# Where a column load stands in the SyncE queue: the last eight modulation tiles of a two-block transformer kernel

## The chip, the cores and the metric

One core of a Trainium2 chip runs the whole program. The metric is the time of one execution in microseconds (us), as the median of three runs; a profiled execution of the same program gives the trace that is read below.

## The reference, cut to what matters

Two transformer blocks on x of 512 rows by 1024 columns, in float32. The first block is modulated by a vector c:

```
c_act = silu(c)
mod = c_act @ ada_w + ada_b                 # 6 * 1024 values
sh1, sc1, ga1, sh2, sc2, ga2 = split(mod, 6)
...
h = rmsnorm(x, pre_ffn_g) * (1 + sc2) + sh2
gate, up = split(h @ w_ffn_in, 2)           # d_ff = 2816
y = (silu(gate) * up) @ w_ffn_out
x = x + ga2 * rmsnorm(y, post_ffn_g)
```

The change lies in the feed-forward part of this block, where `ga2` is still being computed. The second block (retention, latent attention, a feed-forward part with a convolution, a last norm) follows and is untouched.

## The kernel before

**Data and stages.** Activations lie transposed, 128 channels by 512 rows to a chunk. A weight matrix is cut into groups of 256 output columns; a stage is the list of a matrix's groups. The feed-forward part is cut into three: `ffn_in0` (8 groups), `ffn_out0` (4), `ffn_in1` (8), `ffn_out1` (4), `ffn_in2` (6), `ffn_out2` (4). Ahead of `ffn_in0` stands `mix_out` (4 groups) and two norms.

**One group.** Float32 precision comes from three matmul passes on rounded operands, so every group of weights takes this way:

1. SyncE (SP) loads 1 MB into `raw[slot]`, one of two slots (`load`, L286).
2. ScalarE (ACT) copies it, rounded, to `w_hi[slot]` (`split_hi`, L691).
3. VectorE (DVE) writes the rest, `raw - w_hi`, to `w_lo[slot]` (`split_lo`, L1203) and raises `w_lo_done`. Now the slot is free.
4. TensorE (PE) does 48 matmuls, three passes by eight chunks by two tiles of 128 columns (L418; L431 for a stage's first group).
5. The group's results are evacuated. In `ffn_in0` ACT writes `act_a = silu(first tile)` (L943), DVE `act_p = act_a * second tile` (L1503), ACT `mid_hi` (L945), DVE `mid_lo` (L1203).

Each engine carries out its own list in order. On ACT and DVE the evacuation of group k begins with `ahead()`, which splits group k+1: so on DVE `split_lo(k+1)` stands in front of `act_p(k)`, and on ACT `split_hi(k+1)` in front of `act_a(k)`.

**The modulation.** `ada_column` (L1275) multiplies a tile of 128 by 1024 weights with the activated c, and sums it to one column of `mod`, then raises `ada_sum`. There are 48 such tiles of 512 KB. The last eight (`ga2`) share a single buffer, `ada_last`. In `ffn_in0`, DVE ends the evacuation of group k with the column of tile k:

```python
mid_low(DC + PART_AT[part] + k, k, act_p[s])
if part == 0:
    dve.wait_ge(ada_last_full[s], 16 * (i + 1))
    ada_column(ada_last, k + ADA_AT[3])
```

**The SP queue.** All loads are issued by SP, in one list written by hand. `load(stage, k, slot)` first waits until `w_lo_done` says that the group two before it is split, that is, that the slot is free. `load_last(k)` (L350) first waits on `ada_sum` until the column of tile k-1 is done (for k = 0: until the 40 columns before are done), as there is one buffer. In the list of before, `load_last(k)` stands behind the load of group k+2; the loads of `ffn_out0`'s first two groups are groups 8 and 9 of this count. A small load of `positions` (L361) and `ffn_out0`'s last two groups follow, and then the other stages in loops of two groups (`stage_loads`).

Of the kernel before, what the change touches and what calls it, by code (L numbers as in the profile page):

```python
# [49 lines left out]
FFN_PARTS = [8, 8, 6]  # L50
# [4 lines left out]
ADA_AT = [ADA_FIRST + ADA_VAL + sum(ADA_MIX[:n]) for n in range(4)]  # L55
# [49 lines left out]
def plan():  # L105
    out, g = {}, 0
    for name, n, kc in STAGES:
        out[name] = Stage(name, n, kc, g)
        g += n
    order = list(out.values())  # L110
    for a, b in zip(order, order[1:]):
        a.next = b
    return out
# [7 lines left out]
def positive(v):  # L121

    return not isinstance(v, int) or v > 0


def build(nc, dram, out):
    st = plan()
# [25 lines left out]
    def at(name, kb, shape, dt=F32):  # L153

        size = int(np.prod(shape[1:])) * 4
        assert kb * 1024 + size <= ROOM, (name, kb, size, ROOM)
        return nc.alloc_sbuf_tensor_at(name, shape, dt, offset=BASE + int(kb * 1024))
# [20 lines left out]
    ada_last = at("ada_last", 69, [P, D])  # L178
# [62 lines left out]
    with ExitStack() as ctx:  # L241
# [10 lines left out]
        ada_last_full = [sem["ada_l0"], sem["ada_l1"]]  # L252
# [25 lines left out]
        @block.sync  # L278
        def _(sp):
            sp.dma_start(small[:, :], dram["small"]).then_inc(sem["in_const"], 16)  # L280
            sp.dma_start(vec[:, :], dram["vec"]).then_inc(sem["in_vec"], 16)
            def load(stage, k, slot):
                g = stage.g0 + k
                if positive(g - 1):
                    sp.wait_ge(sem["w_lo_done"], g - 1)
                sp.dma_start(raw[slot][:, 0:stage.kc, :].rearrange("p k n -> p (k n)"),  # L286
                             dram["w_" + stage.name][bass.ds(k, 1)].rearrange("g p n -> p (g n)")).then_inc(raw_full[slot], 16)

            def stage_loads(stage):
                with sp.Fori(0, stage.n // 2) as i:  # L290
                    for s in range(2):
                        load(stage, 2 * i + s, s)

            def load_first(c):

                for half in range(2):
                    sp.dma_start(ada_first[:, 2 * c + half], dram["ada"][half * DC + c]).then_inc(sem[f"ada_f{c}"], 16)

            def load_tiles(bufs, a, done):

                for r, buf in enumerate(bufs):
                    sp.dma_start(buf[:, :], dram["ada"][a + r]).then_inc(sem[done], 16)

            sp.dma_start(c_row[:, :], dram["c_row"].to_broadcast([P, D])).then_inc(sem["in_c"], 16)
            sp.dma_start(ones[:, :], dram["mats"][:, 5, :]).then_inc(sem["in_ones"], 16)
            load_first(0)
            for part in range(4):
                two = slice(2 * part, 2 * part + 2)
                sp.dma_start(x[:, two, :], dram["x"][:, two, :]).then_inc(sem[f"in_x{part}"], 16)
            load(st["glu"], 0, 0)  # L310
            load_first(1)
            load_first(2)
            load(st["glu"], 1, 1)
            load_first(3)
            load_first(4)
            load(st["glu"], 2, 0)
            load_first(5)
            load_first(6)
            load(st["glu"], 3, 1)
            load_first(7)  # L320
            sp.dma_start(const_raw[:, :, :], dram["mats"][:, 0:5, :]).then_inc(sem["in_round"], 16)
            for t, k in ((ident, 0), (block_mean, 6)):
                sp.dma_start(t[:, :], dram["mats"][:, k, :]).then_inc(sem["in_mats"], 16)
            for k in range(2):
                load(st["qk"], k, k)
            sp.wait_ge(sem["made_lo"], MADE["pre_mix"] + DC)
            sp.wait_ge(sem["rounded"], 1)
            load_tiles(val_bufs, ADA_FIRST, "ada_val")
            for k in range(2, 4):
                load(st["qk"], k, k - 2)  # L330
            for name in ["val", "gate", "att_out"]:
                stage_loads(st[name])
            sp.wait_ge(sem["o_evac"], HEADS)
            load_tiles(mix_bufs[0], ADA_AT[0], "ada_m0")
            stage_loads(st["conv_out"])
            for k in range(2):
                load(st["mix_out"], k, k)
            sp.wait_ge(sem["mid_f"], DC)
            load_tiles(mix_bufs[1], ADA_AT[1], "ada_m1")
            load(st["mix_out"], 2, 0)  # L340
            sp.wait_ge(sem["ada_sum"], ADA_AT[1])
            sp.dma_start(x[:, :, :], dram["x"]).then_inc(sem["x_back"], 16)
            load_tiles(mix_bufs[2][0:2], ADA_AT[2], "ada_m2")
            load(st["mix_out"], 3, 1)
            sp.wait_ge(sem["ada_sum"], ADA_AT[2])
            load_tiles(mix_bufs[2][2:], ADA_AT[2] + 2, "ada_m2")

            def load_last(k):
                sp.wait_ge(sem["ada_sum"], k + ADA_AT[3])
                sp.dma_start(ada_last[:, :], dram["ada"][k + ADA_AT[3]]).then_inc(ada_last_full[k % 2], 16)  # L350

            for k in range(FFN_PARTS[0] + 2):
                if k < FFN_PARTS[0]:
                    load(st["ffn_in0"], k, k % 2)
                else:
                    load(st["ffn_out0"], k - FFN_PARTS[0], k % 2)
                if k >= 2:
                    load_last(k - 2)

            sp.wait_ge(sem["made_lo"], MADE["attn2"])  # L360
            sp.dma_start(pos_i[:, :], dram["positions"].to_broadcast([P, S])).then_inc(sem["in_pos"], 16)  # L361
            for k in range(2, 4):
                load(st["ffn_out0"], k, k % 2)
            for name in ["ffn_in1", "ffn_out1", "ffn_in2", "ffn_out2"]:
                stage_loads(st[name])
            sp.wait_ge(sem["mid_lo_done"], 8 + FC)
            sp.dma_start(lag[:, :], dram["lag"]).then_inc(sem["in_lag"], 16)
            for name in ["ret_qk", "ret_val", "latent", "ret_gate", "up_v", "up_q", "up_k", "mix_out2",
                         "up0", "down0", "up1", "down1", "up2", "down2"]:
                stage_loads(st[name])  # L370
            for k in range(DC):
                sp.wait_ge(sem["fin_done"], k + 1)
                sp.dma_start(out[:, k], y[:, k]).then_inc(sem["out_done"], 16)
            sp.wait_ge(sem["out_done"], 16 * DC)
# [301 lines left out]
        def _(act):  # L676
# [321 lines left out]
            def ret_pair(stage, i0, beside):  # L998
                def evac(_, slot, k, ahead):
                    i = i0 + k  # L1000
                    for s in range(2):
                        rows, n = slice(HD * s, HD * s + HD), 2 * i + s
                        act.wait_ge(sem["rp_f"], n + 1)
                        A(t_hi[:, :], rp[:, :], ACT.Copy).then_inc(sem["rp_hi"], 1)
                        if s == 0:
                            ahead()
                        elif i < PAIRS - 1:
                            stage_qk(i + 1, rqk, rqk)
                        if n < 4:
                            decays(n + 4)  # L1010
                        if beside:
                            beside(k, s)
                        if n == HEADS - 1:
                            nc.scalar.preload_act_table_set("natural_log_exp_and_others")
                        act.wait_ge(sem["ro_done"], n + 1)
                        A(rqk[rows, i, :], o_ps[rows, :], ACT.Copy).then_inc(sem["ro_evac"], 1)
                    if i < PAIRS - 1:
                        stage_v(i + 1, rv_rows, ret_v[0])
                return evac
# [919 lines left out]
```

## Time and profile before

| | |
|---|---|
| median of 3 runs | 1527.49 us (1526.31 to 1527.97) |
| time of the profiled execution | 1526.31 us |
| its span, first to last instruction | 1524.4 us |
| TensorE busy, of the span | 1400.2 us (92%) |
| VectorE / ScalarE / GpSimd busy | 901.3 us (59%) / 639.4 us (42%) / 123.6 us (8%) |
| mean granted TensorE clock | 0.963 of full |
| HBM traffic, mean | 96 GB/s |

Spans and times of rows below are read from this one execution. "Idle before" is time that an engine stood still just before a row, and the name behind the arrow is what ended it. Rows of matmuls overlap a little, as they are pipelined; the pace is the difference of two starts. The granted clock is 1.00 at 2.4 GHz and 0.50 at 1.2 GHz.

### The profile page before, as it was taken

What the parts mean: (1) busy time and instruction counts of PE and PEld (TensorE: products, weight loads), DVE (VectorE), ACT (ScalarE), POOL (GpSimd) and SP (SyncE); (2) the same over time, 40 slices, a digit from 0 to 9 for tenths busy, and PEclk for the clock granted to TensorE, in tenths of its full rate; (3) what the DMA queues carried; (4) which work ended last, traced back from release to release, by engine and by line L of the source; (5) the groups of instructions that cost most, each with busy time, mean ns of one, the idle gap of its engine ahead of it and who ended that gap; (6) DMA issues with size and microseconds to landing.
All of it is one profiled execution on the core that took longest, in us unless ns stands there. A gap on an engine that the chain in (4) does not pass through costs nothing. (4 is left out here: it accounts for less than half of the span.)

```text
span 1524.4 us, 16797 instructions
## 1 busy us (share of the span) xinstructions
PE 1400.2 (92%) x6318; PEld 1139.1 (75%) x6318; DVE 901.3 (59%) x1101; ACT 639.4 (42%) x820; POOL 123.6 (8%) x87
## 2 busy tenths in 40 slices
PE   4998999989789999999986989857899999999996
PEld 2788888767568888888864878636788888888884
DVE  4798888757764423333237647478656654663663
ACT  3332666563353322222234655456545432441332
POOL 0000000011300470000024000000020000000002
PEclk9999999999899999999997999987999999999998
DMA  9432111036414322222230310110022322223221
GB/s 363 167 139 83 56 55 41 28 139 251 190 69 155 128 96 97 87 107 83 90 111 28 110 57 8 28 63 28 28 83 83 110 86 96 94 83 110 83 68 71
DMA packets 27414, 146.71 MB, mean 96 GB/s; under 512 B 3168, under 2 KB 4192, under 8 KB 14944
## 3 DMA queue, kind: packets, MB, share of 16 engines
q1 hardware_dynamic: 27360, 145.99, 26.7%
q8 instruction: 34, 0.56, 0.1%
q14 instruction: 20, 0.16, 0.0%
HBM read 143.88 MB, written 2.10 MB: 96 GB/s over the span
## 5 line engine op out<-in xcount | busy, mean ns | idle before, releaser
L1203 DVE TENSOR_TENSOR w_lo<-raw,w_hi 128x2048 fp32r<-128x2048 f32 (+4 forms) x120 | 251.6, 2097 | 117.5 <-ACT w_hi L691 113.9
L691 ACT ACTIVATE w_hi<-raw 128x2048 fp32r<-128x2048 f32 (+4 forms) x115 | 197.8, 1720 | 113.8 <-PE psum L418 83.5
L418 PE MATMUL psum<-h_hi,w_hi 128*128 128x512 f32 x736 | 185.4, 393 | 3.1 <-DVE w_lo L1203 3.0
L418 PE MATMUL psum<-h_hi,w_lo 128*128 128x512 f32 x736 | 183.8, 391 | 0.0
L418 PE MATMUL psum<-h_lo,w_hi 128*128 128x512 f32 x736 | 182.9, 390 | 0.0
L418 PEld LDWEIGHTS psum<-h_hi,w_hi 128*128 128x128 f32 x736 | 137.3, 189 | 32.5 <-DVE w_lo L1203 4.4
L418 PEld LDWEIGHTS psum<-h_lo,w_hi 128*128 128x128 f32 x736 | 138.3, 188 | 28.6
L418 PEld LDWEIGHTS psum<-h_hi,w_lo 128*128 128x128 f32 x736 | 137.7, 188 | 28.5 <-issue 0.5
L1818 POOL COPY sq_sum<-sq 128x512 f32<-128x512 f32 x6 | 5.5, 919 | 1193.3 <-ACT sq L735 1193.3
L418 PE MATMUL psum<-xg_hi,w_hi 128*128 128x512 f32 x336 | 85.3, 396 | 0.0
L418 PE MATMUL psum<-xg_hi,w_lo 128*128 128x512 f32 x336 | 85.3, 396 | 0.0
L418 PE MATMUL psum<-xg_lo,w_hi 128*128 128x512 f32 x336 | 85.3, 396 | 0.0
L1503 DVE TENSOR_TENSOR act_p<-act_a,psum 128x512 f32<-128x512 f32 x22 | 15.1, 688 | 112.5 <-PE psum L418 112.5
L418 PE MATMUL psum<-mid_hi,w_hi 128*128 128x512 f32 x312 | 79.8, 396 | 0.0
L418 PE MATMUL psum<-mid_lo,w_hi 128*128 128x512 f32 x312 | 79.6, 396 | 0.0
L418 PE MATMUL psum<-mid_hi,w_lo 128*128 128x512 f32 x312 | 79.6, 396 | 0.0
L418 PEld LDWEIGHTS psum<-xg_hi,w_hi 128*128 128x128 f32 x336 | 63.2, 188 | 15.2
L418 PEld LDWEIGHTS psum<-xg_lo,w_hi 128*128 128x128 f32 x336 | 63.2, 188 | 15.2
L418 PEld LDWEIGHTS psum<-xg_hi,w_lo 128*128 128x128 f32 x336 | 63.2, 188 | 15.1
L1773 DVE TENSOR_TENSOR up_raw<-psum,rs 128x512 f32<-128x512 f32 x44 | 30.3, 689 | 70.8 <-PE psum L418 66.1
L418 PEld LDWEIGHTS psum<-mid_hi,w_hi 128*128 128x128 f32 x312 | 58.6, 188 | 14.3 <-DVE w_lo L1203 0.3
L418 PEld LDWEIGHTS psum<-mid_lo,w_hi 128*128 128x128 f32 x312 | 58.7, 188 | 14.1
(312 smaller groups left out, 2363.3 us busy)
## 6 DMA issues: line engine op xcount, KB each, us to landing
raw<-w_ffn_in SPq DMA_DIRECT2D x22, 1024.0 KB, 4.8
raw<-w_up SPq DMA_DIRECT2D x22, 1024.0 KB, 4.7
ada_first<-ada SPq DMA_DIRECT2D x16, 512.0 KB, 10.6
raw<-w_gate SPq DMA_DIRECT2D x8, 1024.0 KB, 4.7
raw<-w_mix_out SPq DMA_DIRECT2D x8, 1024.0 KB, 4.7
raw<-w_ffn_out SPq DMA_DIRECT2D x8, 1024.0 KB, 4.7
raw<-w_down SPq DMA_DIRECT2D x8, 1024.0 KB, 4.8
ada_mid<-ada SPq DMA_DIRECT2D x11, 512.0 KB, 6.2
```

The source lines that it names most:

```text
L418: last = mm(ps, w[slot][:, k, t * P:(t + 1) * P], xv[:, k0 + k, :], start=first, stop=final)
L691: A(w_hi[slot][:, 0:stage.kc, :], raw[slot][:, 0:stage.kc, :], ACT.Copy).then_inc(sem["w_hi_done"], 1)
L1203: return tt(out_lo, full, high.bitcast(F32), ALU.subtract)
L1503: free(stage, k, lambda: tt(act_p[s][:, :], act_a[s][:, :], bank[2 * s + 1], ALU.mult))
L1773: by_rs = lambda: tt(up_raw[t][s][:, :], bank[2 * s + t], rs[:, :], ALU.mult)
L1818: last = nc.gpsimd.tensor_copy(sq_sum[:, :], sq[q % 2][:, :])
```

## The change

The eight loads of `ffn_in0` and the eight loads of `ada_last` now come out of the loop `stage_loads`, which takes a second argument: a function called behind every group's load. So `load_last(k)` stands right behind the load of group k, not behind that of group k+2. The first two groups of `ffn_out0` are loaded in the loop of their own stage, behind `load_last(7)` and the load of `positions`. The waits themselves, the buffers, the sizes and every other engine's list are as before. The address of the tile in DRAM is now computed from the loop's register.

```diff
-            def stage_loads(stage):
+            def stage_loads(stage, beside=None):
                 with sp.Fori(0, stage.n // 2) as i:
                     for s in range(2):
                         load(stage, 2 * i + s, s)
+                        if beside:
+                            beside(i, s)
...
-            def load_last(k):
+            def load_last(i, s):
+                k = 2 * i + s
                 sp.wait_ge(sem["ada_sum"], k + ADA_AT[3])
-                sp.dma_start(ada_last[:, :], dram["ada"][k + ADA_AT[3]]).then_inc(ada_last_full[k % 2], 16)
-
-            for k in range(FFN_PARTS[0] + 2):
-                if k < FFN_PARTS[0]:
-                    load(st["ffn_in0"], k, k % 2)
-                else:
-                    load(st["ffn_out0"], k - FFN_PARTS[0], k % 2)
-                if k >= 2:
-                    load_last(k - 2)
+                sp.dma_start(ada_last[:, :].rearrange("p (a k) -> p a k", a=1), dram["ada"][bass.ds(k + ADA_AT[3], 1)].rearrange("a p k -> p a k")
+                             ).then_inc(ada_last_full[s], 16)
+
+            stage_loads(st["ffn_in0"], load_last)
 
             sp.wait_ge(sem["made_lo"], MADE["attn2"])
             sp.dma_start(pos_i[:, :], dram["positions"].to_broadcast([P, S])).then_inc(sem["in_pos"], 16)
-            for k in range(2, 4):
-                load(st["ffn_out0"], k, k % 2)
-            for name in ["ffn_in1", "ffn_out1", "ffn_in2", "ffn_out2"]:
+            for name in ["ffn_out0", "ffn_in1", "ffn_out1", "ffn_in2", "ffn_out2"]:
                 stage_loads(st[name])
```

## Rows read from the trace of the kernel before

**Rows 1.** The page's first line: the span.
```profile
span 1524.4 us, 16797 instructions
```

**Rows 2.** TensorE in order of time: start us, us, work, idle time before it.
```profile
442.71 2.14 PE L418 MATMUL psum<-h_hi,w_hi 128*128 128x512 f32 x8 [1.50 <-DVE w_lo L1203]
453.77 1.98 PE L418 MATMUL psum<-h_hi,w_hi 128*128 128x512 f32 x8
...
519.05 0.40 PE L431 MATMUL psum<-mid_hi,w_hi 128*128 128x512 f32 x1
```

**Rows 3.** SP's issues in order of time.
```profile
390.01 20.61 SPq L286 DMA_DIRECT2D raw<-w_ffn_in  x3
410.66 0.43 SPq L350 DMA_DIRECT2D ada_last<-ada  x1
442.69 0.33 SPq L286 DMA_DIRECT2D raw<-w_ffn_in  x1
445.97 0.33 SPq L350 DMA_DIRECT2D ada_last<-ada  x1
...
457.44 0.33 SPq L350 DMA_DIRECT2D ada_last<-ada  x1
...
512.11 0.43 SPq L361 DMA_DIRECT2D pos_i<-positions  x1
...
535.54 33.75 SPq L286 DMA_DIRECT2D raw<-w_ffn_in  x4
```

**Rows 4.** Who waited for whom, in SP's queue: us in total, times, longest.
```profile
SPq L350 <- DVE mod L1275: 50.6, 7, 8.9
```

**Rows 5.** DVE in order of time: evacuation, split, and a later split.
```profile
454.02 0.69 DVE L1503 TENSOR_TENSOR act_p<-act_a,psum 128x512 f32<-128x512 f32 x1 [5.88 <-PE psum L418]
...
458.75 2.29 DVE L1203 TENSOR_TENSOR w_lo<-raw,w_hi 128x2048 fp32r<-128x2048 f32 x1 [1.33 <-ACT w_hi L691]
...
532.88 2.49 DVE L1203 TENSOR_TENSOR w_lo<-raw,w_hi 128x2048 fp32r<-128x2048 f32 x1 [6.82 <-ACT w_hi L691]
```

**Rows 6.** ACT in order of time: table loads and splits.
```profile
455.50 1.28 ACT L691 ACT_TABLE_LOAD   x1
456.79 1.92 ACT L691 ACTIVATE w_hi<-raw 128x2048 fp32r<-128x2048 f32 x1
459.47 1.28 ACT L943 ACT_TABLE_LOAD   x1 [0.76 <-PE psum L418]
...
498.91 1.91 ACT L691 ACTIVATE w_hi<-raw 128x2048 fp32r<-128x2048 f32 x1
```

**Rows 7.** Issues in single short stretches: KB, us from issue to landing.
```profile
ada_last<-ada SPq DMA_DIRECT2D x1, 512.0 KB, 5.8
...
raw<-w_ffn_in SPq DMA_DIRECT2D x1, 1024.0 KB, 4.8
...
ada_last<-ada SPq DMA_DIRECT2D x1, 512.0 KB, 3.2
pos_i<-positions SPq DMA_DIRECT2D x1, 256.0 KB, 3.5
```

**Rows 8.** TensorE after two idle times; then two stretches with the granted clock (PEclk, third number from the right).
```profile
331.07 0.79 PE L431 MATMUL psum<-h_hi,w_hi 128*128 128x512 f32 x1 [3.95 <-DVE w_lo L1203]
...
822.21 0.79 PE L431 MATMUL psum<-h_hi,w_hi 128*128 128x512 f32 x1 [2.97 <-DVE h_lo L1532]
...
331.00:337.10 6.10, 6.03 (x14) 4.77 (x15) 2.44 (x4) 4.63 (x3) 0.00 (x0) 0.50 0.27 86
822.20:825.20 3.00, 2.99 (x7) 2.42 (x8) 3.00 (x2) 1.89 (x3) 2.71 (x3) 0.50 0.00 0
```

**Rows 9.** The end of `mix_out`: three engines in order of time.
```profile
397.53 1.29 DVE L1275 CUSTOM_DVE_ANT_0 ada_side<-ada_side,c_row,vec 128x1024 f32<-128x1024 f32 x1 [7.54 <-DMA ada_mid<-ada]
...
400.71 2.03 PE L418 MATMUL psum<-mid_lo,w_hi 128*128 128x512 f32 x8
...
402.50 4.47 POOL L1821 TENSOR_TENSOR sq_sum<-sq_sum,sq 128x512 f32<-128x512 f32 x2 [8.95 <-ACT sq L735]
```

**Rows 10.** The last angle table on GpSimd, and its first use on ACT.
```profile
563.79 0.62 POOL L1856 TENSOR_SCALAR cos_mla<-turns 128x512 f32<-128x512 f32 x1
...
652.43 0.62 ACT L955 ACTIVATE sin_ret<-sin_ret 128x512 f32<-128x512 f32 x1
```

## The prediction, made before the changed kernel ran

> **What bounds the kernel now.** The page first: the span is 1524.4 us [rows 1], and TensorE is busy for 92% of it (the table above). The reader is to ask what bounds the stretch that the change touches, so the next view is TensorE in order of time through `ffn_in0` [rows 2]. Group 2 starts at 453.77 and `ffn_out0` at 519.05; six groups in 65.28 us are 10.88 us a group with no idle time between them. TensorE's own pace sets this stage, and everything else has slack. Only group 1, at 442.71, waited 1.50 us. What is after it (the rest of `ffn_out0`, then `ffn_in1`) follows without a gap, so a microsecond lost here is lost at the end.
>
> How much slack the loads have is seen in SP's queue [rows 3]. Before, the load of group 3 goes out at 442.69, when the split of group 1 frees its slot, and TensorE wants it two groups later. The columns go out one by one when the column before is done: 445.97 behind column 0, 457.44 behind column 1. The view of waits says the same in sum [rows 4]: the issues of `ada_last` were held seven times, 50.6 us in all, for a column, 8.9 us at the most. In the order of before this waiting costs nothing, because the next weights are out already when SP begins to wait.
>
> **The change, part by part.**
>
> *What it removes.* The ten-step unrolled list becomes a loop. No bytes, no wait and no work on another engine goes. SP's own issue time is not on the path.
>
> *What it moves.* `load_last(k)` is moved ahead of the loads of groups k+1 and k+2. It brings its wait with it: until column k-1 is summed, which is the last thing that DVE does in the evacuation of group k-1. Behind this wait now stands the load of group k+1. So raw(k+1) can go out only at the end of the evacuation of group k-1, not at the split of group k-1, which lies at the start of the evacuation of group k-2. Groups 0 and 1 are not hurt: load 0 stays at 390.01, and load 1 goes out behind the 40th column (about 408: the load at 410.29 came with the end of the split that followed that column, and a split takes 2.29, rows 3 and 5), 30 us ahead of its use. From group 2 on it is a chain. In it DVE, too, is late: `split_lo(k+1)` stands in front of `act_p(k)`, so DVE can't evacuate group k, nor sum column k, before raw(k+1) has come. The loop is closed: act_p(k-1), column k-1, issue, landing of raw(k+1), split on ACT, split on DVE, act_p(k).
>
> *One round of the chain,* from act_p to act_p:
> - act_p to the next column issue: 454.02 [rows 5] to 457.44 [rows 3], 3.42 us, with mid_hi, mid_lo and the column in it.
> - issue of the column tile to landing of the weights issued right behind it. Before has this pair only the other way round: weights at 410.29 (390.01 + 20.61 less 0.33, rows 3), column at 410.66, which landed 5.8 us later, at 416.46 [rows 7]. So 1.5 MB take 6.15 us from the first issue. Alone, 1 MB takes 4.8 and 512 KB 3.2 [rows 7]. Taken: 6.15. The bound from below is that the transfers do not add up: 0.37 between the two issues (410.29 to 410.66) and 4.8, 5.17.
> - landed to the split on DVE: 456.79 [rows 6] to 458.75 [rows 5], 1.94 us; the split 2.29 us [rows 5].
> - Sum 13.80 us against TensorE's 10.88.
> - In the rounds that bring raw(3) and raw(5), ACT also loads a table, 1.28 us, right ahead of the split; the row at 459.47 shows such a load placed behind the wait, not ahead of it [rows 6]. The split of group 7, the later one at even k, has none (that of group 6, at 498.91, begins without, and the last steps are unrolled like it). 15.08 us for these two rounds; if the load were done during the wait, 13.80.
>
> *The sum.* Column 1 goes out at 445.97 as before, since nothing ahead of it moves. raw(2) lands at 452.12 and is split at 456.35, where before group 2 started at 453.77. Then split(3) 471.43, split(4) 485.23, split(5) 500.31, split(6) 514.11, split(7) 527.91. Group 0 of `ffn_out0` now stands behind column 7 and `positions`: a round of 13.80 and 0.8 us for 256 KB more (half of the 1.6 us between 512 KB and 1 MB, rows 7), so 542.51. Before it started at 519.05 [rows 2]: **+23.5 us.** The load of its group 1 goes out right behind and is wanted 11 us later, so from there the kernel runs at its old pace. TensorE never bounds in between: it is done 10.9 us after each split, and the next split is 13.8 or 15.1 away.
>
> *The loop on SP.* An issue written out follows its releaser by 0.02 to 0.1 us; in a loop, the issue at 535.54 [rows 3] follows the end of the split at 532.88 + 2.49 = 535.37 [rows 5] by 0.17. Some 0.15 us more in seven rounds are +1.0; double it, as each round has two issues, for the upper bound of 2.1, and 0 for the lower.
>
> *The clock.* TensorE will stand still for 2.6 to 4.2 us before each group (456.35 less 453.77; 13.80 and 15.08 less 10.88). After 3.95 us of idle time at 331.07 it ran 6.1 us at a granted 0.50 (1.2 GHz), and after 2.97 us at 822.21 it ran 3.0 us so [rows 8]: half of each is lost, 3.05 and 1.5 us. After the 1.50 us at 442.71 [rows 2] nothing was lost. Inside the stage the loss is hidden, since 10.88 + 3.05 = 13.93 is about one round. Only at the start of `ffn_out0`, where TensorE bounds again, can it be seen: 0 to 3.05 us, taken 1.5. The Trainium skill (TensorE: Matmul & The Clock Gate, section What's actually happening) says "the default state is throttled, and activity releases the throttle"; by it every restart would be paid, and nearly all of this stays inside the rounds here too.
>
> Sum: 23.5 + 1.0 + 1.5 = +26.0 us on the profiled 1526.31, 1552.3. The median of the runs is 1.2 us above the profiled one: **1553.5.** The Trainium skill (DMA: Bandwidth & Descriptors, section Anatomy of one DMA) gives, for DMAs issued by GpSimd, 2.0 us and bytes over 436 GB/s, an estimate of 5.6 us for the 1.5 MB. Against the 6.15 of the trace it would make the loss 3.8 us smaller. The trace has the very pair on the very queue, so the trace is taken.
>
> *What can gain.* At the end of `mix_out`, DVE waits 7.54 us for column tiles, until 397.53 [rows 9]; load 1 is in the queue behind them now and will be gone from there. But what ends that stage is TensorE (400.71 + 2.03, rows 9), then GpSimd's sums (402.50 to 406.97), and these wait on TensorE. Only the sums could be shorter (4.47 us, with DVE's columns beside them), by 2 us at the most; taken at 0.
>
> *Angle tables.* `positions` goes out some 20 us later than 512.11 [rows 3]. GpSimd's last table was done at 564.4 and first wanted at 652.43 [rows 10]: 88 us of slack, and the user moves by the same amount. Nothing.
>
> **Rivals.**
> - *Smaller loss: the two transfers do not add up,* or the table load is done during the wait. The first takes 0.98 us off seven rounds (-6.9), the second 2.6. Both: 1544. For it: the 512 KB tile goes out first and is small. Against it: the one pair in the trace. 0.12.
> - *The clock bounds.* If the half clock, once fallen at a gap, lasted for the whole group, 48 matmuls at 0.427 us (6.1 us for 14 matmuls is 0.436, rows 8) would take 20.5 us. Seven groups of 20.5 instead of 10.88 are +67, 1594. Against it: after both gaps the full clock came back within 3 to 6 us of work. 0.03.
> - *The change does not bite:* the weights still come in time. It needs a round below 10.88 us, that is, 3 us off a chain whose every link is a row. 0.03, at 1527.5.
> - *Faster.* The stage is not slowed, and the queue freed at the end of `mix_out` shortens the sums of GpSimd by up to 2 us: 1525.5. It decides only if the round is under 10.88, and the tiles then land early enough that DVE's columns end before 402.5; they end at about 408 now, and the 1 MB that goes is worth some 1.6 us. 0.02.
>
> **The numbers.** The forecast has 0.80, the rest as above. The range takes the low bounds (transfers that don't add up in part, no loop cost, no clock cost) to 1545 and the high ones (2.1 for the loop, 3.05 for the clock, and transfers of 6.7 us) to 1560. A difference of 0.2% (3 us) is about what tells a change of this kernel from none. Slower 0.95, same 0.03, faster 0.02.
>
> **What would show it.** In the changed profile: the issue of weights k+1 right behind that of column k; landings about 6 us after the column's issue; DVE's split(k+1) waiting on ACT and ACT on DMA of `w_ffn_in` from group 2 on; six or seven gaps of TensorE of 2.6 to 4.2 us; `ffn_out0` starting about 24 us later than 519.05; a granted clock below 1.00 in the stage; and the same pace from `ffn_in1` on. Wrong would be: TensorE gaps that vanish after group 3 (then a link overlaps that I took for serial), or gaps as wide but a group that takes 14 us and more (then the clock is in the sum).

## The result: slower by 2.3%, 1.4 us beyond the range

The changed kernel takes 1561.38 us (median of four executions) against 1527.73 of the kernel before: +33.7 us. One of the four took 3719.56 us at the full clock, in the slow state, and nothing here explains it; the ratio of 1.0230 (95% interval 1.0216 to 1.0245) is that of the 19 fast executions, whose times are 1559.8 to 1567.3. Forecast were 1553.5 us and a range of 1545 to 1560.

The page of the changed kernel, first line and TensorE's [rows 1]:

```profile
span 1559.9 us, 16871 instructions
...
PE 1415.3 (91%) x6318; PEld 1147.9 (74%) x6318; DVE 901.2 (58%) x1101; ACT 639.0 (41%) x820; POOL 123.9 (8%) x87
```

The number of matmuls is the same; the 35.5 us more of span are idle time and slow clock. The waits of SP's queue [rows 4] name the place; the columns now hold SP 137.1 us instead of 50.6:

```profile
SPq L353 <- DVE mod L1271: 137.1, 8, 36.6
```

TensorE in order of time [rows 2] (a matmul that waits shows its idle time in brackets): groups 2 and 3, then `ffn_out0`, then its second group.

```profile
457.15 3.68 PE L414 MATMUL psum<-h_hi,w_hi 128*128 128x512 f32 x8 [4.78 <-DVE w_lo L1199]
...
472.15 2.11 PE L414 MATMUL psum<-h_hi,w_hi 128*128 128x512 f32 x8 [2.21 <-DVE w_lo L1199]
...
548.79 0.79 PE L427 MATMUL psum<-mid_hi,w_hi 128*128 128x512 f32 x1 [5.29 <-DVE w_lo L1199]
...
561.90 2.03 PE L414 MATMUL psum<-mid_hi,w_hi 128*128 128x512 f32 x8
```

Seven gaps, each ended by `w_lo`. From group 0's first matmul (426.93; 428.45 before) to `ffn_out0`'s first, the stage takes 121.86 us instead of 90.60: +31.3. What holds `w_lo` is seen on ACT [rows 6]: the split waits 8 to 11 us for the weights' DMA, and the table load stands behind that wait, as forecast:

```profile
452.78 1.91 ACT L687 ACTIVATE w_hi<-raw 128x2048 fp32r<-128x2048 f32 x1 [10.29 <-DMA raw<-w_ffn_in]
...
466.48 1.28 ACT L687 ACT_TABLE_LOAD   x1 [8.10 <-DMA raw<-w_ffn_in]
467.77 1.92 ACT L687 ACTIVATE w_hi<-raw 128x2048 fp32r<-128x2048 f32 x1
...
483.56 1.91 ACT L687 ACTIVATE w_hi<-raw 128x2048 fp32r<-128x2048 f32 x1 [10.18 <-DMA raw<-w_ffn_in]
```

On DVE [rows 5] the chain closes: split(k+1), and only then act_p(k).

```profile
456.93 0.68 DVE L1499 TENSOR_TENSOR act_p<-act_a,psum 128x512 f32<-128x512 f32 x1
...
469.73 2.29 DVE L1199 TENSOR_TENSOR w_lo<-raw,w_hi 128x2048 fp32r<-128x2048 f32 x1 [9.41 <-ACT w_hi L687]
471.93 0.68 DVE L1499 TENSOR_TENSOR act_p<-act_a,psum 128x512 f32<-128x512 f32 x1
...
485.50 2.29 DVE L1199 TENSOR_TENSOR w_lo<-raw,w_hi 128x2048 fp32r<-128x2048 f32 x1 [10.19 <-ACT w_hi L687]
487.71 0.68 DVE L1499 TENSOR_TENSOR act_p<-act_a,psum 128x512 f32<-128x512 f32 x1
```

The round with the table load took 15.00 us (forecast 15.08), the one without 15.78 (forecast 13.80). The surprise is in the landings. SP's issues [rows 3], and the landing of two of them (KB, us from issue):

```profile
444.59 0.33 SPq L353 DMA_DIRECT2D ada_last<-ada  x1
445.45 0.33 SPq L286 DMA_DIRECT2D raw<-w_ffn_in  x1
460.47 0.33 SPq L353 DMA_DIRECT2D ada_last<-ada  x1
461.07 0.33 SPq L286 DMA_DIRECT2D raw<-w_ffn_in  x1
```

```profile
raw<-w_ffn_in SPq DMA_DIRECT2D x1, 1024.0 KB, 7.2
...
raw<-w_ffn_in SPq DMA_DIRECT2D x1, 1024.0 KB, 5.3
```

Weights of groups 2, 4 and 6 were issued 0.86 us behind the column tile and landed 7.1 to 7.2 us later; those of 3, 5 and 7 followed by 0.60 and landed after 5.3. Counted from the column's issue, as in the forecast: 8.1 and 5.9, where 6.15 was taken for all. The share of busy DMA engines shows what a late landing looks like; 40 slices of 444 to 454 (the late one), then of 460 to 468 (the early one), in tenths:

```profile
DMA  0000009679999777756996223333323210000000
```

```profile
DMA  0000000956899999997999899978200000000000
```

The bytes are the same. In the early one nearly all engines work to the end. In the late one the share falls to five to seven tenths in the middle, for some 1.5 us, and two to three tenths are still at work for some 2.5 us after the rest is done. This fits a part of the engines that begins late with the weights; the view is a mean over all 16 and does not show which.

### The profile page after: what moved, and what is told of

It reads as the page before. It is cut to its first block and busy times, and to the rows that moved or that the text cites. A ratio compares the mean times of both kernels' runs of the same rounds, so it can differ in the third digit from the quotient of the medians.

```text
span 1559.9 us, 16871 instructions
## 1 busy us (share of the span) xinstructions
PE 1415.3 (91%) x6318; PEld 1147.9 (74%) x6318; DVE 901.2 (58%) x1101; ACT 639.0 (41%) x820; POOL 123.9 (8%) x87
## 5 line engine op out<-in xcount | busy, mean ns | idle before, releaser
L414 PE MATMUL psum<-h_hi,w_hi 128*128 128x512 f32 x736 | 191.8, 403 | 22.6 <-DVE w_lo L1199 22.6
L414 PEld LDWEIGHTS psum<-h_hi,w_hi 128*128 128x128 f32 x736 | 140.8, 194 | 55.1 <-issue 22.3
L414 PEld LDWEIGHTS psum<-mid_hi,w_lo 128*128 128x128 f32 x312 | 58.6, 188 | 14.2
```

Of the source, the lines that this page charges most:

```text
L414: last = mm(ps, w[slot][:, k, t * P:(t + 1) * P], xv[:, k0 + k, :], start=first, stop=final)
```

## The experiments

Three theories of the whole loss and of its unexpected part: **A**, the wait for the column ahead of the weights makes the loss, and the slow rounds follow the loop's branch; **B**, the slow rounds belong to slot 0 or to the addresses of even groups; **C** (after the first four runs), they come of the spacing of the two issues. "Stage" is the time from the first matmul of group 0 to the first of `ffn_out0` in the profiled execution (90.60 before). Each ratio is against the kernel before on the same chip. The experiments ran on three chips, where the kernel before took 1528.0 us (first four), 1526.6 (the next four) and 1526.2 (last three).

**Written out.** The changed order, without the loop:

```diff
-            stage_loads(st["ffn_in0"], load_last)
+            for k in range(FFN_PARTS[0]):
+                load(st["ffn_in0"], k, k % 2)
+                load_last(k)
```

`load_last(k)` keeps its wait; only its address is fixed.

> The order of the change (column load k right behind weights k), but the 16 issues written out with fixed addresses, no loop. Theory A (the wait ahead of the weights makes the loss; four of its seven rounds are 2 us longer because an issue behind the loop's branch comes later and lands later): all seven rounds are alike, 13.8 or 15.1 us, the issues 0.37 us apart, the landing of weights about 5.8 us after their issue; time about 8 us below the changed kernel, 1553. Theory B (the 2 us belong to slot 0 or to the addresses of even groups): even groups still land 7.2 us after their issue, 1560. If the loop itself were the whole loss: 1528.

Measured 1554.3 us, ratio 1.0170 (1.0148 to 1.0192), stage 114.99 (+24.4; the sum of the forecast without a loop was +23.5). The issues are 0.37 us apart, and the weights of all six groups land after 5.5 to 6.0 us, even and odd:

```profile
460.25 0.33 SPq L352 DMA_DIRECT2D ada_last<-ada  x1
460.62 0.43 SPq L286 DMA_DIRECT2D raw<-w_ffn_in  x1
```

```profile
raw<-w_ffn_in SPq DMA_DIRECT2D x1, 1024.0 KB, 5.6
```

Nothing lands late on slot 0 here, so B falls, and some 7 us of the changed kernel's stage are the loop's doing, though not by its instructions' own time.

**Loop turned.** Weights 0 and column 0 in front of the loop, weights 7 and column 7 behind, so that the branch falls ahead of odd groups:

```diff
+            load(st["ffn_in0"], 0, 0)
+            load_last(0, 0)
+            with sp.Fori(0, 3) as i:
+                load(st["ffn_in0"], 2 * i + 1, 1)
+                load_last(i, 1)
+                load(st["ffn_in0"], 2 * i + 2, 0)
+                load_last(i + 1, 0)
+            load(st["ffn_in0"], 7, 1)
+            load_last(3, 1)
```

> The order of the change, with the loop turned by one step: weights 0 and column 0 are taken out in front, weights 7 and column 7 behind, so that the loop's branch falls between column 2i and weights 2i+1. Theory A (branch): now the odd groups land late, about 7.2 us after their issue, and the even ones after 5.3; three slow rounds and the one behind positions instead of four, time 1559 to 1561. Theory B (slot or address): the even groups stay the late ones.

1558.0 us, ratio 1.0199 (1.0180 to 1.0218), stage 118.99. The long spacing (0.88) moved to the odd groups 3 and 5, but only group 3 landed late (7.3); group 5 landed after 5.2, and group 6, with a spacing of 0.59 and no branch ahead of it, after 6.7. The time is 1 us below what the branch theory gave (1559 to 1561), and in detail that theory failed.

**Two buffers.** The column tiles take turns in two buffers:

```diff
-                sp.wait_ge(sem["ada_sum"], k + ADA_AT[3])
-                sp.dma_start(ada_last[:, :]...
+                sp.wait_ge(sem["ada_sum"], k + ADA_AT[3] - 1)
+                sp.dma_start(ada_lasts[s][:, :]...
...
+            sp.wait_ge(sem["ada_sum"], ADA_AT[3])
             stage_loads(st["ffn_in0"], load_last)
```

> The changed kernel's loop and order, but the column tiles take turns in two buffers, so that column load k waits only for column k-2. Theory A: the weights behind it are no longer held, no gap of TensorE in the stage, 1527 to 1529, as before. Rival (the loop or the place of the transfers costs, not the wait): still over 1540.

1536.8 us, ratio 1.0064 (1.0043 to 1.0085): not what was expected. The stage is 90.56, unhurt; what was lost lies before it. The added wait in front of weights 0 sent them out at 405.7 instead of 390.0, and group 0 began at 438.66, 10.2 us later than before. The wait was a needless one, and the run is a small case of the same fault: a wait in SP's list holds what stands behind it.

**Order back.** The loop with the order of before:

```diff
+            for k in range(2):
+                load(st["ffn_in0"], k, k)
+            with sp.Fori(0, 3) as i:
+                for s in range(2):
+                    load(st["ffn_in0"], 2 * i + s + 2, s)
+                    load_last(i, s)
+            for s in range(2):
+                load(st["ffn_out0"], s, s)
+                load_last(3, s)
...
```

> A loop as in the changed kernel, with the order of before: column load k behind the weights of group k+2, ffn_out0's first two groups ahead of columns 6 and 7. Theory A: 1527 to 1529, the loop alone costs nothing. Rival (loop, register addresses): over 1535.

1526.5 us, ratio 0.9994 (0.9984 to 1.0004), stage 90.57. A loop with register addresses costs nothing where its loads are ahead of their use.

**Two buffers again,** without the extra wait (the edit above less its one added line in front of the stage).

> As the run with two buffers, without the wait that had stood ahead of weights 0 by mistake (it alone moved the start of the stage by 10 us). Loop and order of the changed kernel, column load k waits for column k-2. Theory A (the wait on the column just before is the cause): 1526 to 1529, no gap of TensorE in the stage although weights still land up to 7.5 us after their issue. Rival (loop and late landings cost by themselves): 1535 and more.

1526.6 us, ratio 0.9998 (0.9988 to 1.0008), stage 90.60. The order is the changed kernel's, weights still land late (issues and landing below), and TensorE has one idle time in the stage, 0.86 us ahead of group 1:

```profile
457.88 0.33 SPq L354 DMA_DIRECT2D ada_last<-ada  x1
458.75 0.33 SPq L287 DMA_DIRECT2D raw<-w_ffn_in  x1
```

```profile
raw<-w_ffn_in SPq DMA_DIRECT2D x1, 1024.0 KB, 7.4
```

```profile
443.01 2.14 PE L415 MATMUL psum<-h_hi,w_hi 128*128 128x512 f32 x8 [0.86 <-DVE w_lo L1200]
```

With the wait one column further back, the whole loss is gone. The wait on the column just before, ahead of the weights, is the cause.

**Weights first.** SP waits for the same column, but issues the weights ahead of the tile:

```diff
+            load(st["ffn_in0"], 0, 0)
+            for k in range(FFN_PARTS[0]):
+                sp.wait_ge(sem["ada_sum"], k + ADA_AT[3])
+                if k < 7:
+                    load(st["ffn_in0"], k + 1, (k + 1) % 2)
+                else:
+                    load(st["ffn_out0"], 0, 0)
+                load_last(k)
...
```

Here `load_last(k)` has no wait of its own.

> Written out; SP waits for column k-1 as in the changed kernel, but then issues the weights of group k+1 first and column tile k behind them. Theory A: the wait stays on the chain, the 512 KB tile does not: weights land 4.8 us after their issue, rounds of 12.4 us (13.7 with the table load), ffn_out0 starts about 13 us later than before, 1541 to 1543. Rival (the order of the two transfers does not matter): as the written-out kernel, 1554.

1540.2 us (1541 to 1543 expected), ratio 1.0087 (1.0068 to 1.0105), stage 104.49 (+13.9, expected +13). The weights land after 4.6 to 4.8 us, the tile behind them after 5.5 to 5.7:

```profile
raw<-w_ffn_in SPq DMA_DIRECT2D x1, 1024.0 KB, 4.6
ada_last<-ada SPq DMA_DIRECT2D x1, 512.0 KB, 5.5
```

This prices the two parts of the +24.4 of the written-out kernel: 13.9 for the wait alone, 10.5 for the tile that goes ahead of the weights (and of `ffn_out0`'s weights, ahead of `positions` too).

**One ahead.** Column load k behind the weights of group k+1, one step of lead instead of none or two (the list above, with the wait moved from in front of the weights to in front of `load_last(k)`).

> Written out; column load k stands behind the weights of group k+1 instead of behind those of k (the change) or of k+2 (before). The weights of k+1 then wait for column k-2 only. From the rows: they land about 6 us after it, and ACT wants them about 7.2 us after it (when group k-1 is done on TensorE). Theory A: hidden by about 1 us, 1526 to 1529. Rival (any lead under two groups costs): 1530 and more.

1526.4 us, ratio 0.9998 (0.9988 to 1.0007), stage 90.59. The weights issued at 456.33 landed 5.5 us later, at 461.9, and ACT split them at 464.77: 3 us of slack, more than the 1 us worked out.

**Spacing.** Written out, the changed order, with empty waits (long satisfied) between the column tile and the weights. A sweep in three runs; the edit is against the written-out kernel, the numbers of waits by group are those of the first run:

```diff
+            EMPTY = {2: 3, 3: 6, 4: 0, 5: 9, 6: 1, 7: 4}
             for k in range(FFN_PARTS[0]):
+                for _ in range(EMPTY.get(k, 0)):
+                    sp.wait_ge(sem["in_const"], 16)
                 load(st["ffn_in0"], k, k % 2)
```

> Written out, with the order of the change, and 3, 6, 0, 9, 1 and 4 empty waits (long satisfied) between column load k-1 and the weights of groups 2 to 7, so that the spacing of the two issues differs from group to group, without any loop. Theory C (the late landing comes of the spacing, 0.86 instead of 0.37 or 0.60 us): weights land 5.6 us after their issue where the spacing is small, and 7.2 where it is 0.8 us or more. Theory D (it comes of the branch, whatever the spacing): all land after 5.3 to 5.8.

> As before with 9, 9, 12, 7, 8 and 14 empty waits for groups 2 to 7, so that even and odd groups meet spacings of 0.6 to 0.85 us. Theory C: 7 us and more from about 0.65 us on, on either slot, 5.4 below. Rival (the one late landing of the run before was chance, or of group 5 alone, which landed late in other kernels too): only group 5 late.

> Written out, order of the change, with 20, 30, 40, 55, 70 and 90 empty waits ahead of the weights of groups 2 to 7 (0.034 us each by the run before: spacings of about 1.1 to 3.4 us). Theory C: late landings only where the column tile's transfer is just over or ending when the weights' one is set up; with spacings well beyond that, they land after 4.7 us, as a load alone does. Rival: every spacing over 0.6 us lands after 7 us or more.

No branch stands in any of them. The late landing is back without it; group 5 of the first run, issues 0.68 us apart:

```profile
486.33 0.33 SPq L351 DMA_DIRECT2D ada_last<-ada  x1
487.01 0.33 SPq L286 DMA_DIRECT2D raw<-w_ffn_in  x1
```

```profile
raw<-w_ffn_in SPq DMA_DIRECT2D x1, 1024.0 KB, 7.7
```

In the run with wider spacings, group 5 at a spacing of 2.08 us:

```profile
raw<-w_ffn_in SPq DMA_DIRECT2D x1, 1024.0 KB, 5.2
```

All weights that were issued right behind a column tile with nothing else in the queue ahead of the two, in the profiled executions of both kernels and the experiments (*weights first* has no such pair):

| spacing of the issues, us | pairs | landing of the weights after their own issue, us |
|---|---|---|
| 0.37 to 0.43 | 19 | 5.3 to 6.0 |
| 0.50 to 0.68 | 23 | 5.1 to 5.6 in 20; 6.7, 7.7, 7.7 |
| 0.70 to 1.30 | 20 | 6.0 to 7.9 in 18; 5.2, 5.9 |
| 1.59 to 3.10 | 13 | 4.6 to 5.2 |
| 3.62 to 3.63 | 4 | 4.7, 4.7; 6.1, 6.4 |

Even and odd groups stand in each of the first three rows, loops and written-out lists in the second and third (all of the first are written out). So the spacing moves the landing without slot, address or branch, but it does not fix it.

The expectations were met in part. In the first run no spacing reached 0.8 us, so theory C was tested at 0.68 alone, where it came late; theory D (all after 5.3 to 5.8) falls with that one. In the second run C failed: instead of 7 us and more from 0.65 on, a spacing of 0.67 gave 5.1, and 0.70 to 0.81 gave 5.9 to 6.4. Its rival (only group 5 late) failed as well: group 5 landed after 5.3. In the run with wider spacings C held: 7.4 at 1.02, 6.4 at 1.30, 5.2 to 4.8 from 1.59 on. The times of the three runs, one execution each: 1555.2 (stage 116.68), 1557.3 (117.64), 1562.7 (124.70).

**All spaced.** 14 empty waits for each of groups 2 to 7:

> Written out, order of the change, 14 empty waits (0.85 us spacing) ahead of the weights of all groups 2 to 7. This doubles the suspected cost. Theory C: six rounds of 15.8 and 17.1 us instead of 13.5 and 14.9; each longer by the 0.48 us of the waits and about 1.7 us of later landing, so some 13 us above the written-out kernel, 1566 to 1569, though nothing but waiting SP was added. Rival (only the waits count): +3, 1557.

1563.0 us, ratio 1.0237 (1.0219 to 1.0255), stage 127.97, which is 13.0 us more than written out without them. Expected were 1566 to 1569, some 13 us above the written-out kernel; the median is 8.7 above its median, 10.6 if each is taken against the kernel before on its own chip. The profiled execution is the slowest of the four (1561.0 to 1568.8). The issues are 0.80 to 0.83 us apart and the weights land after 6.3 to 7.9, every one later than any of the written-out kernel's:

```profile
446.56 0.33 SPq L351 DMA_DIRECT2D ada_last<-ada  x1
447.39 0.33 SPq L286 DMA_DIRECT2D raw<-w_ffn_in  x1
```

```profile
raw<-w_ffn_in SPq DMA_DIRECT2D x1, 1024.0 KB, 7.9
```

The empty waits themselves are 6 x 0.45 = 2.7 us; nearly all of the rest is later landing (the six landings are 9.2 us longer in sum). At this one spacing groups 3 and 5 landed after 6.3 to 6.4 and the others after 7.3 to 7.9, so something besides the spacing has a part; it was not looked for.

No experiment was faster than the kernel before; three (order back, two buffers again, one ahead) cannot be told from it.

## Why the prediction missed, step by step

- **What bounds the stage, and the closed chain:** right. The issue of the weights behind the column, ACT waiting on DMA, DVE's split ahead of act_p and seven gaps are all in the trace; the gaps are 0.9 to 5.3 us where 2.6 to 4.2 were forecast. Undoing the wait alone (two buffers again) undid the whole loss.
- **act_p to column issue,** forecast 3.42: 456.93 to 460.47 is 3.54. **ACT's split to DVE's:** 467.77 to 469.73, 1.96 for 1.94 (the rows of before, 456.79 and 458.75, give 1.96 too). **The table load** in two rounds and behind the wait: right.
- **Issue of the column tile to landing of the weights, taken as 6.15 us in all seven rounds: here the prediction failed.** It measured 6.01, 6.04 and 5.91 us in the rounds of the odd groups, but 8.19, 8.09 and 8.08 in those of groups 2, 4 and 6, and 8.94 in the one behind `positions` (6.95 forecast). Landing is taken here from the column's issue to ACT's start. Four terms are some 2 us too short, 7.9 us in sum, and three are 0.5 too long in sum. These 7.4 us are more than the whole difference between the stage's 31.3 and the forecast's 24.5. The price came from a pair issued 0.37 us apart. In the loop the spacing is 0.60 and 0.86 us; the three landings at 0.86 are the late ones, and at 0.70 to 1.30 us 18 of 20 land after 6.0 to 7.9, where 0.37 to 0.43 gives 5.3 to 6.0. The fourth late one, behind `positions`, is not the loop's: in the written-out kernel, too, ACT began on these weights 8.68 us after the column's issue, so the 0.8 us for 256 KB more was too little in either.
- **The loop, +1.0 us for its instructions:** mis-sized together with it; the loop cost 6.9 us (121.86 against 114.99). Its instructions widen the spacing by 0.23 and 0.49 us. That the wider spacing alone brings late landings is shown without a loop (*all spaced*); why it does is open. The kernel written out has +24.4 us for the forecast's +23.5, in part by luck: its term behind `positions` is 1.7 us over the forecast, and all else is 0.8 under it in sum.
- **The upper bound.** 1560 allowed transfers of 6.7 us, half a microsecond above the one row. That was no bound: the only pair in the trace had another order and another spacing, and nothing in it excluded more.
- **The clock, 1.5 us at `ffn_out0`:** about right. Its first group took 13.11 us (548.79 to 561.90) instead of 11.20, 1.9 us; the stretch has a granted clock of 0.85 (windows of the changed kernel):

```profile
548.80:561.90 13.10, 13.10 (x48) 10.46 (x49) 6.11 (x6) 2.93 (x3) 12.49 (x8) 0.85 0.45 160
```

  Inside the changed kernel's stage TensorE lost speed after the gaps of 4.6 to 4.8 us (eight matmuls in 3.68 us at 457.15) and none after those of 2.2 us (2.11 at 472.15), and it was hidden, as forecast. The length of the gap alone does not tell: in *all spaced* one of 2.10 us (at 508.27) lost speed, eight matmuls in 3.4 us, and in the second spacing run one of 3.72 us (at 502.10) lost none. The Trainium skill (TensorE: Matmul & The Clock Gate, section What's actually happening) has activity release the throttle; the trace agrees, at 548.79 nine matmuls were slow and then the full pace came back.
- **What can gain, taken at 0:** nothing is seen of it. The changed kernel's group 0 began 1.5 us earlier, but SP's issues were 1.0 us early at 359.26 (360.29 before) and 1.3 at 386.33 (387.66) already, ahead of the first changed instruction.
- **The same pace from `ffn_in1` on: missed by 4.0 us.** From the first load of `ffn_in1` to the end the profiled execution took 992.9 us, before 988.9. In the eleven experiments, which leave that part alone, it took 988.7 to 992.7. 0.9 us of it are the last norm's sum on TensorE, in the changed kernel and before:

```profile
1548.26 2.08 PE L386 MATMUL psum<-sq_sum,ones 128*128 128x512 f32 x2 [4.19 <-POOL sq_sum L1817]
```

```profile
1513.72 1.15 PE L390 MATMUL psum<-sq_sum,ones 128*128 128x512 f32 x2 [4.19 <-POOL sq_sum L1821]
```

  The same work after the same idle time, at half the clock in one and at the full clock for most of it in the other. What makes the rest, and whether it has to do with the change, was not tested. The 35.5 us of span are then 31.3 for the stage, 1.7 for `ffn_out0`, 4.0 from there on, less 1.5 at the start; the forecast had 24.5, 1.5 and nothing. Without either the 7.4 us of landing or these 4.0 the time would have stayed within the range.
- **The rivals:** smaller loss, clock as bound, no effect and faster are all out; the smaller-loss rival had the right question (do the two transfers add up?) and, for four of the seven rounds, the wrong sign.

## What to carry to other kernels

In a queue that issues in order, look at each load not only for its own wait but for the wait of what stands in front of it: one step of lead (the weights of group k+1 ahead of column tile k) was enough here, and no lead cost 2.3%. A second buffer for the waiting tile did as well. When a load comes onto the critical chain, price it by a pair with the same order and the same spacing of issues, and if there is none, let the range be wide.

## What the runs showed of the hardware

- Two DMAs of one queue behind each other don't add up by bytes alone. 1 MB behind 512 KB landed 5.3 to 6.0 us after its issue at a spacing of 0.37 to 0.43 us, mostly 6.0 to 7.9 at 0.70 to 1.30, and 4.6 to 5.2 at 1.59 to 3.10 (alone: 4.8, rows 7). So a wait that is inserted in front of an issue can cost several times its own time (*all spaced*: 2.7 us of waits, 13.0 us of stage). The Trainium skill (DMA: Bandwidth & Descriptors, section Why a DMA increments its semaphore by 16 and not by 1) says that a DMA's engines "finish independently", and the semaphore counts them; the trace agrees, as in the late landing two to three tenths of the engines work for 2.5 us after the others. Why they would begin late stays open: no view here shows single engines.
- The last row of the table has two late ones, hidden in both kernels: group 5 of the kernel before (issued at 461.06, 6.1 us) and of *order back* (6.4), where the same spacing gave 4.7 two groups later. In both, one packet of 16 KB of the instruction queue ("q8 instruction") falls into the transfer; this is its row for 461 to 468 of the kernel before:

```profile
q8 instruction: 1, 0.02, 0.8%
```

  No such packet falls into the late landings of the changed kernel, so it is not their cause. Whether it is the cause of these two was not tested.
- An ACT table load stands behind the wait of the instruction that needs it (466.48, after 8.10 us of idle time), so it lies on the chain although ACT had been idle for long: 1.28 us in two rounds of seven.
